# One step of a pipelined DeltaNet loop reordered on four engines, with a convolution tap moved from GpSimd to ScalarE

## The chip, the cores and the metric

The kernel runs on the 8 cores of one Trainium2 chip. Each core takes one batch element and the cores do not talk to each other. The metric is the device time of the slowest core, in microseconds (us). Fewer is better. Engine names follow the profile: PE is TensorE, DVE is VectorE, ACT is ScalarE, POOL is GpSimd, SP is SyncE.

## The reference, cut to what matters

Two layers, each `x + RMSNorm(mixer(RMSNorm(x)))`, with 2048 tokens and 1024 channels per core. Layer 0 is a gated DeltaNet, layer 1 a gated short convolution. The change touches layer 0 alone:

```
proj = h @ w_in                                  # q, k, v: 4096 columns; z: 2048; beta, decay: 32
qkv  = silu(causal_depthwise_conv(qkv, conv_w))  # width 4
q, k = l2_normalize(q), l2_normalize(k)          # 8 key heads, 16 value heads, 128 wide
# per head: chunked gated delta rule
ia = tril(k_beta k^T * decay, -1) + I            # triangular system per chunk, solved for u and w
v_new = u - w S;  o = q_dec S + (q k^T * decay) v_new;  S = S * sd + k_dec^T v_new
o = rms_norm(o, norm_w) * silu(z)                # per head
y = o @ w_out
```

The kernel uses chunks of 128 tokens in place of 64, which leaves the result as it is.

## The kernel before, in words

Layer 0 is a software pipeline of 32 steps. A step `s` covers 256 tokens (two chunks, `cb` 0 and 1) of 4 value heads, so 8 steps go over the tokens for one group of heads and 4 such groups make the 32 steps. The function `pe_slot(s)` and its sisters `act_slot`, `dve_slot` and `pool_slot` write out by hand, for each engine, the order in which the parts of one step are issued. Each engine runs its list strictly in order, and semaphores hold it where data from another engine is missing. In one step five streams are interleaved:

- **Projection and convolution** (`k = s + 4`): four units `4k..4k+3` (q, k and two v heads, 512 tokens each). A unit is 8 matmuls of 512 columns into PSUM bank 0 (`pe_unit`), a copy to `craw` on ACT (`act_cp`), tap 0 of the convolution on POOL (`pool_tap`, L1152) and taps 1 to 3 on DVE (`dve_tap`, L866). Silu of all four units stands at the end of the ACT step, and a square of q and k for their norm. One step later come the column sums by a matmul with ones in f32 (`pe_ones_qk`, L393), logarithm and exponential (`act_qkn`), and the scaling on DVE (`dve_qk`, L879).
- **Inverse of the triangular system** (`p = s + 1`): `pe_kk` (L296 on) forms k k^T, q k^T and k^T. DVE forms `AT`, `N0`, a first factor, `qkm` and `kdec` (L890 to L914). Six doubling levels follow. A level is `pe_q` (L325), `dve_q` (L937), `pe_uv` (L334, L337), `dve_uv` (L949), each waiting for the one before.
- **Recurrence** (`s`), twice per step: `r0`, `x`, `S` and `o` on PE, with ACT copies between and one DVE add for the state.
- **Decay tables** (`s + 2`): `pe_E`, `act_D`, `pe_G`, `act_grow`.
- **Output gate**: the z projection (`pe_z`, 32 matmuls of 256 columns) at the end of the PE step, its silu on ACT, and for step `s - 1` the sum of squares (`pe_ones_o`, L404), logarithm and exponential (`act_on`), and two products of 1024 columns on POOL (`pool_gate`, L1193, L1197), whose result SP stores.

POOL also forms the decayed q and k (L1157) and state (L1187), and issues the weight loads. Steps -4 to -1 fill the pipeline, steps 28 to 32 drain it. In front of them the input is normalized and transposed; after them come the output projection of layer 0 and the whole of layer 1, which the diff leaves as they are.

In the code below `un`, `prep`, `rec` and `dec` say whether a stream has work in this step.

Of the kernel before, what the change touches and what calls it, by code (L numbers as in the profile page):

```python
# [27 lines left out]
def build_program():  # L28
# [20 lines left out]
    with ExitStack() as st:  # L49
        sem = lambda n: st.enter_context(nc.semaphore(n))  # L50

        def alloc(stack, name, shape, dty=F32):
# [342 lines left out]

        def pe_ones_o(pe, s, k, prep):
            pe.wait_ge(o_sq, 2 * s + 2)
            pe.wait_ge(o_ln, s)
            if k < NK:
                pe.wait_ge(j_ln, k + 1)  # L400
            elif prep:
                pe.wait_ge(d_kdec, s + 3)
            for cb in range(2):
                i = pe.matmul(bank(6 + cb), lhsT=onesF[:], rhs=ra[s % 2][:, cb], start=True, stop=True)  # L404
            i.then_inc(o_on, 1)
# [25 lines left out]
        def pe_z(pe, s, half):  # L431
            if s % 8 == 0 and half == 0:
# [1 line left out]
            if half == 0:
                pe.wait_ge(j_cp, min(4 * (s + 5), 4 * NK))
                pe.wait_ge(z_si, max(2 * s - 1, 0))
            else:
                pe.wait_ge(d_S, n_state(2 * s + 1))
                pe.wait_ge(a_x, 2 * s + 2)
# [1 line left out]
            for hh in range(2):
                for kc in range(8):
                    i = pe.matmul(psum[:, 5 * half, hh * 256:(hh + 1) * 256], lhsT=wz[:, 2 * half + hh, kc, :], rhs=hT[:, kc, t0:t0 + 256], start=(kc == 0), stop=(kc == 7))  # L443
            i.then_inc(z_mm, 1)
# [948 lines left out]
```

## Time and profile before

| | us |
|---|---|
| median of 3 runs | 2202.92 (2200.14 to 2203.6) |
| the profiled execution | 2207.9 |
| its span on the slowest core (core 5) | 2206.4 |
| spans of the 8 cores | 2175.4 to 2206.4 |
| PE busy in the span | 1632.3 (74%) |
| DVE busy | 1306.4 (59%) |
| ACT busy | 898.4 (41%) |
| POOL busy | 752.2 (34%) |

The busy shares are means over phases with different limits, so each phase is read by itself. The 32 steps of layer 0 take the span from 198.5 to 1465.7 us; the fill in front of them begins at 148 us. The granted clock of PE is a share of 2.4 GHz; 0.5 is 1.2 GHz.

### The profile page before, as it was taken

The page shows a single profiled execution, that of the slowest core. Times are in us where ns is not written, and L with a number is a line of the kernel's source. Part 1 is how long each engine was busy: PE and PEld are TensorE (multiplying, and loading weights), DVE is VectorE, ACT ScalarE, POOL GpSimd, SP SyncE. Part 2 cuts the span into 40 slices and gives each one's busy share as a digit, 9 for nine tenths or more (in the row PEclk, how much of TensorE's full clock was granted, in tenths as well). Part 3 has the DMA queues.
Part 4 walks back from the last instruction along what each step waited for, and adds up shares of the span by engine and source line. Part 5 has one row for each costly group of instructions (what it writes and reads, how often), then busy time and mean ns, then how long its engine had stood idle before and what let it go on. Part 6 is the DMA issues. An engine that isn't in the chain of part 4 may idle for free.

```text
span 2206.4 us, 36700 instructions; the slowest of 8 cores (2175.4 to 2206.4 us)
## 1 busy us (share of the span) xinstructions
PE 1632.3 (74%) x13012; PEld 932.3 (42%) x13012; DVE 1306.4 (59%) x1483; ACT 898.4 (41%) x1329; POOL 752.2 (34%) x726
## 2 busy tenths in 40 slices
PE   0047767767777677676776776676699999999998
PEld 0023544444444444444544444442344444444443
DVE  1056887777877877878777776512453444434433
ACT  1155545545556455464554554442241111111121
POOL 7003244433534434445334344340003444443200
PEclk9998999989989898999998997677899999999999
DMA  4530004000213002022002002429632455455043
GB/s 58 90 79 1 1 7 48 6 11 6 25 19 36 11 6 25 11 25 26 10 6 30 6 6 35 96 59 191 166 124 20 39 58 58 39 58 58 3 161 124
DMA packets 186081, 101.34 MB, mean 46 GB/s; under 512 B 146480, under 2 KB 171056, under 8 KB 185904
## 3 DMA queue, kind: packets, MB, share of 16 engines
q0 software_dynamic: 121744, 37.82, 17.3%
q1 hardware_dynamic: 64160, 61.18, 9.7%
q8 instruction: 109, 1.79, 0.3%
q14 instruction: 68, 0.56, 0.1%
HBM read 111.63 MB, written 25.17 MB: 62 GB/s over the span
## 4 chain that ended last, share of the span: by engine, by line
PE 48%; DVE 15%; issue 14%; ACT 13%; another core or an unknown queue 4%; SPq 3%; DMA 1%; POOL 1%; DVEq 0%; ACTq 0%; POOLq 0%
PE psum L556 20%; PE psum L530 8%; DVE g_t L866 7%; PE psum L284 5%; PE psum L404 3%; DVE g_Q L937 2%; PE psum L334 2%; SPq L1334 2%; DVE g_qkv L879 2%; PE psum L325 2%; ACT L650 1%; PE psum L337 1%; PE psum L443 1%; ACT g_VU L692 1%
## 5 line engine op out<-in xcount | busy, mean ns | idle before, releaser
L556 PE MATMUL psum<-hT,sc_w 128*128 128x512 bf16 x2048 | 445.4, 381 | 3.5 <-ACT hT L764 3.3
L866 DVE SCALAR_TENSOR_TENSOR g_t<-g_craw,gcw,g_t 128x512 f32<-128x512 f32 x384 | 371.3, 968 | 21.6 <-POOL g_t L1152 12.6
L556 PEld LDWEIGHTS psum<-hT,sc_w 128*128 128x128 bf16 x2048 | 200.6, 98 | 247.5 <-issue 8.8
L1152 POOL TENSOR_SCALAR g_t<-g_craw,gcw 128x512 f32<-128x512 f32 x128 | 100.8, 787 | 598.0 <-ACT g_craw L633 597.9
L284 PE MATMUL psum<-hT,g_w 128*128 128x512 bf16 x1024 | 284.1, 427 | 7.7 <-ACT g_craw L633 7.7
L949 DVE TENSOR_TENSOR g_VU<-g_VU,psum 128x1024 bf16<-128x1024 bf16 x160 | 195.3, 1220 | 152.5 <-PE psum L337 151.5
L530 PE MATMUL psum<-wo,yT 128*128 128x512 bf16 x1024 | 235.9, 394 | 21.9 <-DVE o_tmp L1021 21.9
L334 PE MATMUL psum<-g_VU,g_Q 128*128 128x64 bf16 x1536 | 83.5, 201 | 146.3 <-DVE g_Q L937 145.3
L783 ACT COPY o_tmp<-psum 128x512 f32<-128x512 f32 x64 | 37.5, 587 | 372.0 <-PE psum L556 372.0
L530 PEld LDWEIGHTS psum<-wo,yT 128*128 128x128 bf16 x1024 | 102.5, 101 | 149.5 <-issue 54.8
L325 PE MATMUL psum<-g_VU,g_AT 128*128 128x64 bf16 x1536 | 81.2, 198 | 113.1 <-DVE g_VU L949 90.2
L284 PEld LDWEIGHTS psum<-hT,g_w 128*128 128x128 bf16 x1024 | 103.6, 108 | 130.9 <-issue 59.3
L334 PEld LDWEIGHTS psum<-g_VU,g_Q 128*128 128x128 bf16 x1536 | 71.2, 103 | 205.9 <-issue 204.4
L937 DVE TENSOR_TENSOR g_Q<-psum,maskL 128x512 bf16<-128x512 f32 x160 | 109.8, 686 | 73.3 <-PE psum L325 69.6
L1052 DVE TENSOR_TENSOR sc_cu<-psum,o_tmp 128x512 f32<-128x512 f32 x64 | 44.3, 692 | 179.0 <-ACT o_tmp L783 179.0
L665 ACT ACTIVATE g_x<-psum 128x512 bf16<-128x512 f32 x64 | 38.3, 598 | 261.4 <-PE psum L363 261.4
L1266 POOL TENSOR_SCALAR xt<-sc_cu,sc_cw 128x512 f32<-128x512 f32 x64 | 44.9, 701 | 273.7 <-DVE sc_cu L1052 273.7
L1269 POOL TENSOR_TENSOR yT<-xt 128x512 bf16<-128x512 f32 x64 | 81.0, 1266 | 157.7 <-DVE xt L1060 157.7
L325 PEld LDWEIGHTS psum<-g_VU,g_AT 128*128 128x128 bf16 x1536 | 69.2, 101 | 146.8 <-issue 142.3
L443 PE MATMUL psum<-hT,g_wz 128*128 128x256 bf16 x1024 | 125.6, 277 | 0.2
L633 ACT ACTIVATE g_craw<-psum 128x512 f32<-128x512 f32 x128 | 76.3, 596 | 117.0 <-PE psum L284 117.0
L879 DVE SCALAR_TENSOR_TENSOR g_qkv<-g_s,g_sq 128x512 bf16<-128x512 f32 x64 | 109.0, 1706 | 2.3 <-ACT g_sq L652 2.2
(165 smaller groups left out, 2933.9 us busy)
## 6 DMA issues: line engine op xcount, KB each, us to landing
sc_w<-sc_w_in POOLq DMA_DIRECT2D x64, 256.0 KB, 8.3
xstream<-x SPq DMA_DIRECT2D x16, 512.0 KB, 7.9
g_w<-gdn_w_in POOLq DMA_DIRECT2D x32, 256.0 KB, 8.8
y_scratch<-g_y SPq DMA_DIRECT2D x32, 256.0 KB, 2.4
yT<-y_scratch SPq DMA_DIRECT2D x4, 2048.0 KB, 25.2
xt<-x SPq DMA_DIRECT2D x16, 512.0 KB, 4.3
x_scratch<-xt SPq DMA_DIRECT2D x16, 512.0 KB, 5.0
xt<-x_scratch SPq DMA_DIRECT2D x16, 512.0 KB, 3.4
```

The costliest lines, as they stand in the source:

```text
L284: i = pe.matmul(bank(0), lhsT=gw[:, r, kc, :], rhs=hT[:, kc, nb * 512:(nb + 1) * 512], start=(kc == 0), stop=(kc == 7))
L325: i = pe.matmul(psum[:, 2, a * 64:(a + 1) * 64], lhsT=AT[:, a, :], rhs=lo(VU[p % 2][:, 1, a, :], 1 << lv), start=True, stop=True)
L334: i = pe.matmul(psum[:, 3, a * 64:(a + 1) * 64], lhsT=Qb[:, lv - 1, a, :], rhs=up(VU[p % 2][:, 0, a, :], b), start=True, stop=True)
L443: i = pe.matmul(psum[:, 5 * half, hh * 256:(hh + 1) * 256], lhsT=wz[:, 2 * half + hh, kc, :], rhs=hT[:, kc, t0:t0 + 256], start=(kc == 0), ...
L530: i = pe.matmul(bank(b0 + half), lhsT=(yT[:, j, t * 128:(t + 1) * 128] if l else y0[:, t // 4, j, (t % 4) * 128:(t % 4 + 1) * 128]), rhs=w ...
L556: i = pe.matmul(bank(SCB[m % 2][ty]), lhsT=sw[(4 * j + ty) % NSW][:, kc, :], rhs=hT[:, kc, nb * 512:(nb + 1) * 512], start=(kc == 0), stop ...
L866: i = dve.scalar_tensor_tensor(out=t1[:, e, :], in0=craw[:, e, kk:kk + 512], scalar=gcw[:, kk, j:j + 1], in1=t1[:, e, :], op0=ALU.mult, op ...
L879: dve.scalar_tensor_tensor(out=ring[:, slot3(b), r, :], in0=s1[:, e, :], scalar=(1.0 if e else QSCALE), in1=sq[:, e, :], op0=ALU.mult, op1 ...
L937: i = dve.tensor_tensor(out=dst.rearrange("p (a m) b -> p a m b", a=8), in0=src.rearrange("p (a m b) -> p a m b", a=8, b=b), in1=m, op=ALU ...
L949: i = dve.tensor_tensor(out=v, in0=v, in1=psum[:, 3:5, :].rearrange("p t (m b) -> p t m b", b=b), op=ALU.subtract)
L1152: pool.tensor_scalar(out=t1[:, n % 4, :], in0=craw[:, n % 4, 0:512], scalar1=gcw[:, 0, j:j + 1], scalar2=0.0, op0=ALU.mult, op1=ALU.add).t ...
L1269: pool.tensor_tensor(out=yT[:, j, c0:c0 + 512], in0=st1[m % 2], in1=sg[m % 2], op=ALU.mult).then_inc(c_y, 1)
```

## The change

- **ACT**: the silu of a step's units moves into the next step (`act_silu_qk`, `act_silu_v`) and stands together with the silu of z, ahead of all logarithms and exponentials. `act_cp` issues a second copy of the same PSUM bank, scaled by the last tap's weight, into `t1`.
- **POOL**: `pool_tap` is gone. `pool_gate` is cut from two products over both chunks to four over one chunk each. The decayed q waits for the first factor (`d_V1`). The halo copy is split in two, and the z weights for the next group of heads are loaded one step earlier, ahead of the gate.
- **DVE**: still three taps for each unit, now numbered 0 to 2 on top of ACT's product. The taps of units 2 and 3 move into the next step, into levels 1 to 3; in a step's end one tap stands behind the last level in place of three.
- **PE**: units alternate between banks 0 and 1 and are issued in halves of 4 matmuls between levels; the z projection moves to the first part of the step, in four pieces; `pe_ones_o` is split; the output `o` goes to bank 5, which the recurrence uses too; the last unit stands behind the last level.
- New waits: `pe_r0` and `pe_o` for the reader of bank 5, `pe_ones_qk` for the logarithm of `act_on`, the first two units for the end of the decay set-up, `act_silu_v` for taps of its own step. `mneg` shrinks to one head's mask and is broadcast; `za` is doubled.

```diff
-        def pe_unit(pe, n):
+        def pe_unit(pe, n, part):
-            if n == 0:
-                pe.wait_ge(s_bgdve, 1)
-            pe.wait_ge(j_cp, n)
-            if n % 4 == 0 and s >= 1:
-                pe.wait_ge(z_si, 2 * s - 1)
-            for kc in range(8):
-                i = pe.matmul(bank(0), lhsT=gw[:, r, kc, :], ...
+                if n < 2:
+                    pe.wait_ge(s_bgdve, 4)
+                if n >= 2:
+                    pe.wait_ge(j_cp, n - 1)
+                if e < 2 and s >= 0:
+                    pe.wait_ge(z_si, 2 * s + e + 1)
+            for kc in range(4 * part, 4 * part + 4):
+                i = pe.matmul(bank(n % 2), lhsT=gw[:, r, kc, :], ...
...
         def pe_r0(pe, s, cb):
+            pe.wait_ge(o_oa, g)
...
         def pe_o(pe, s, cb):
-            pe.wait_ge(o_oa, g)
+            if has_next(g):
+                pe.wait_ge(d_S, n_state(g))
-                o = psum[:, 1, hq * 128:(hq + 1) * 128]
+                o = psum[:, 5, hq * 128:(hq + 1) * 128]
...
         def pe_ones_qk(pe, k, prep):
+            if k >= 4:
+                pe.wait_ge(o_ln, k - 3)
...
         def act_cp(act, n):
-            act.activation(out=craw[:, n % 4, 3:515], in_=bank(0), func=AF.Copy).then_inc(j_cp, 1)
+            act.activation(out=craw[:, e, 3:515], in_=bank(n % 2), func=AF.Copy)
+            act.activation(out=t1[:, e, :], in_=bank(n % 2), func=AF.Copy, scale=gcw[:, 3, j:j + 1]).then_inc(j_cp, 1)
...
-        def pool_tap(pool, n):
-            pool.tensor_scalar(out=t1[:, n % 4, :], in0=craw[:, n % 4, 0:512], scalar1=gcw[:, 0, j:j + 1], ...
...
         def pool_gate(pool, s):
-            pool_done(pool.tensor_tensor(out=r[:], in0=r[:], in1=za[:]..., op=ALU.mult))
+            for cb in range(2):
+                pool_done(pool.tensor_tensor(out=r[:, cb], in0=r[:, cb], in1=za[s % 2][:, :, cb, :], op=ALU.mult))
-            pool.tensor_tensor(out=yst[s % 2][:]..., in0=r[:], in1=oa[s % 2][:], op=ALU.mult).then_inc(o_y, 1)
+            for cb in range(2):
+                pool.wait_ge(s_pool, pool_n[0] - 1 + cb)
+                i = pool.tensor_tensor(out=yst[s % 2][:, :, cb * 128:(cb + 1) * 128], in0=r[:, cb], in1=oa[s % 2][:, cb], op=ALU.mult)
+            i.then_inc(o_y, 1)
```

The new orders of a full step, each in the order of issue (`n = 4k` is the first unit of this step, `m = n - 4` the first of the last one, `p = s + 1`, `e = s + 2`; a unit's `0` and `1` are its halves):

```
PE    kk(p), r0(s,0), z0, z1, x(s,0), u1(p), z2, S(s,0), q1, z3, uv1, ones_o(s-1,0), o(s,0),
      q2, ones_o(s-1,1), uv2, unit n, q3, unit n+1 (0), uv3, unit n+1 (1), q4, r0(s,1), uv4,
      ones_qk(k-1), q5, x(s,1), unit n+2 (0), uv5, unit n+2 (1), S(s,1), E(e), q6, o(s,1),
      uv6, G(e), unit n+3
ACT   r0(s,0), x(s,0), u1(p), Sbf(s,0), silu z 0, silu_qk(k-1), silu z 1, cp n, silu_v(k-1),
      o(s,0), on(s-1), cp n+1, r0(s,1), qkn(k-1), x(s,1), cp n+2, D(e), Sbf(s,1), o(s,1),
      grow(e), cp n+3
DVE   AT, N0, V1, qkm, kdec, q1, S(s,0), uv1, tap m+2 (0), tap m+2 (1), q2, tap m+2 (2), uv2,
      tap m+3 (0), tap m+3 (1), q3, tap m+3 (2), uv3, tap n (0), q4, tap n (1), uv4, tap n (2),
      q5, tap n+1 (0), uv5, qk(k-1,0), S(s,1), qk(k-1,1), q6, tap n+1 (1), uv6, tap n+1 (2)
POOL  halo 0, Ssd(s,0), [one weight load], qd(p), kg(p), Ssd(s,1), halo 1, [z weights],
      gate(s-1) in four pieces, [weight loads]
```

Before, the order of DVE behind the last level was `uv6, tap n+3 (1), (2), (3)`, and the PE order ended `..., uv5, o(s,1), G(e), z half 0, q6, z half 1, uv6`, with `ones_qk` ahead of uv1, `ones_o` ahead of uv2, and each unit in one piece.

## Rows read from the trace of the kernel before

**Rows 1.** Windows: length; busy (x) of PE, PEld, DVE, ACT, POOL; PEclk; DMA, GB/s.

```profile
148.00:198.50 50.50, 34.95 (x158) 14.36 (x157) 32.36 (x47) 29.15 (x38) 10.83 (x16) 0.90 0.00 1
...
230.00:262.50 32.50, 26.21 (x298) 17.88 (x296) 27.78 (x34) 17.28 (x26) 10.45 (x11) 0.92 0.01 1
262.50:1338.40 1075.90, 757.29 (x8040) 497.03 (x8037) 846.30 (x888) 583.14 (x808) 440.95 (x409) 0.93 0.13 17
1338.40:1379.30 40.90, 25.92 (x274) 19.09 (x270) 24.75 (x24) 20.14 (x27) 17.12 (x15) 0.75 0.28 42
1379.30:1413.20 33.90, 24.50 (x270) 18.33 (x266) 16.91 (x19) 15.24 (x21) 12.70 (x10) 0.69 0.78 154
1413.20:1465.70 52.50, 34.78 (x331) 24.96 (x328) 18.29 (x21) 24.12 (x33) 12.24 (x7) 0.71 0.04 11
```

**Rows 2.** DVE's groups from 262.5 to 1338.4 us (27 steps).

```profile
L866 DVE SCALAR_TENSOR_TENSOR g_t<-g_craw,gcw,g_t 128x512 f32<-128x512 f32 x324 | 322.2, 994 | 6.0 <-DVE g_t L866 0.5
L949 DVE TENSOR_TENSOR g_VU<-g_VU,psum 128x1024 bf16<-128x1024 bf16 x135 | 164.8, 1220 | 119.5 <-PE psum L337 118.5
L879 DVE SCALAR_TENSOR_TENSOR g_qkv<-g_s,g_sq 128x512 bf16<-128x512 f32 x54 | 98.5, 1824 | 0.0
L937 DVE TENSOR_TENSOR g_Q<-psum,maskL 128x512 bf16<-128x512 f32 x135 | 92.6, 686 | 61.7 <-PE psum L325 58.5
```

**Rows 3.** Timeline, one step: the gate's products and what runs beside them.

```profile
760.96 0.39 PE L334 MATMUL psum<-g_VU,g_Q 128*128 128x64 bf16 x8
...
762.75 2.35 POOL L1193 TENSOR_TENSOR g_ra<-g_ra,g_za 128x1024 f32<-128x1024 f32 x1
762.83 2.81 DVE L879 SCALAR_TENSOR_TENSOR g_qkv<-g_s,g_sq 128x512 bf16<-128x512 f32 x1
...
765.30 2.54 POOL L1197 TENSOR_TENSOR g_y<-g_ra,g_oa 128x1024 bf16<-128x1024 f32 x1 [0.20 <-POOL g_ra L1193]
765.57 2.82 DVE L866 SCALAR_TENSOR_TENSOR g_t<-g_craw,gcw,g_t 128x512 f32<-128x512 f32 x1
...
768.92 0.74 DVE L866 SCALAR_TENSOR_TENSOR g_t<-g_craw,gcw,g_t 128x512 f32<-128x512 f32 x1
...
769.14 0.58 PE L334 MATMUL psum<-g_VU,g_Q 128*128 128x64 bf16 x8 [4.33 <-DVE g_Q L937]
...
770.37 3.62 PE L284 MATMUL psum<-hT,g_w 128*128 128x512 bf16 x8
```

**Rows 4.** Timeline, the first part of the same step.

```profile
740.29 0.39 PE L296 MATMUL psum<-g_qkv 128*128 128x128 bf16 x4
...
741.17 2.46 DVE L866 SCALAR_TENSOR_TENSOR g_t<-g_craw,gcw,g_t 128x512 f32<-128x512 f32 x3
...
743.02 1.89 PE L284 MATMUL psum<-hT,g_w 128*128 128x512 bf16 x8
...
743.54 1.22 DVE L890 TENSOR_TENSOR g_AT<-psum,g_D 128x1024 bf16<-128x1024 f32 x1
...
747.54 1.21 DVE L914 TENSOR_TENSOR g_kdec<-psum,g_kd 128x1024 bf16<-128x1024 bf16 x1
...
749.66 1.94 PE L393 MATMUL psum<-g_sq,onesF 128*128 128x512 f32 x4
```

**Rows 5.** ACT's groups, 262.5 to 1338.4 us.

```profile
L681 ACT ACTIVATE g_oa<-psum,gnw 128x512 f32<-128x512 f32 x54 | 36.8, 682 | 0.0
...
L650 ACT ACT_TABLE_LOAD x27 | 34.6, 1283 | 3.3 <-PE psum L393 2.9
...
L650 ACT ACTIVATE g_sq<-psum 128x1024 f32<-128x1024 f32 x27 | 27.7, 1025 | 0.3
```

**Rows 6.** POOL's groups, 262.5 to 1338.4 us.

```profile
L1152 POOL TENSOR_SCALAR g_t<-g_craw,gcw 128x512 f32<-128x512 f32 x108 | 83.6, 774 | 433.1 <-ACT g_craw L633 433.0
...
L1130 POOL DMA_DIRECT2D g_wz<-gdn_w_in x12 | 10.8, 917 | 0.1
```

**Rows 7.** DVE's timeline in the fill: its first taps.

```profile
153.45 10.31 DVE L866 SCALAR_TENSOR_TENSOR g_t<-g_craw,gcw,g_t 128x512 f32<-128x512 f32 x12
```

More of the change, by code:

```diff
@@ L386, in pe_o, with pe_ones_o @@
             i.then_inc(o_o, 1)
+        def pe_ones_o(pe, s, cb, prep):
+            if cb == 0:
+                pe.wait_ge(o_sq, 2 * s + 2)
+                pe.wait_ge(o_ln, s)
+                if prep:
+                    pe.wait_ge(d_kdec, s + 3)
+            i = pe.matmul(bank(6 + cb), lhsT=onesF[:], rhs=ra[s % 2][:, cb], start=True, stop=True)
+            if cb:
+                i.then_inc(o_on, 1)
         def pe_ones_qk(pe, k, prep):
             pe.wait_ge(j_sq, k + 1)
-            if prep:
+            if k >= 4:
+                pe.wait_ge(o_ln, k - 3)
+            elif prep:
                 pe.wait_ge(d_kdec, k - 1)
@@ L394, in pe_ones_qk @@
             i.then_inc(j_on, 1)
[L396 to L405, printed above, removed]
         def pe_E(pe, p):
@@ L429, in pe_G, with pe_z @@
             i.then_inc(e_G, 1)
[L431 to L432 removed]
+        def pe_z(pe, s, h):
+            half, hh = divmod(h, 2)
+            if h == 0 and s % 8 == 0:
                 pe.wait_ge(s_wz, 64 * (s // 8 + 1))
[L434 to L439, printed above, removed]
+            if hh == 0:
+                pe.wait_ge(j_cp, min(4 * s + 15 + half, 4 * NK))
+                pe.wait_ge(z_si, max(2 * s - 1 + half, 0))
             t0 = (s % 8) * 256
[L441 to L444, printed above, removed]
+            for kc in range(8):
+                i = pe.matmul(psum[:, half, hh * 256:(hh + 1) * 256], lhsT=wz[:, h, kc, :], rhs=hT[:, kc, t0:t0 + 256], start=(kc == 0), stop=(kc == 7))
+            if hh:
+                i.then_inc(z_mm, 1)
         def pe_slot(pe, s):
             p, k, e = s + 1, s + 4, s + 2
+            n = 4 * k
             prep, rec, un, dec = 0 <= p < NSTEP, 0 <= s < NSTEP, k < NK, 0 <= e < NSTEP
+            fin, qn = 1 <= s <= NSTEP, 1 <= k <= NK
             if prep:
@@ L640, in act_silu, with act_silu_v @@
                     act.wait_ge(j_qk, 2 * k)
-                if e == 2 and b >= 3:
-                    act.wait_ge(r_r0, 2 * (2 * b - 4))
-                dst = s1[:, e, :] if e < 2 else ring[:, slot3(b), r, :]
-                act.activation(out=dst, in_=t1[:, e, :], func=AF.Silu).then_inc(j_si, 1)
+                act.activation(out=s1[:, e, :], in_=t1[:, e, :], func=AF.Silu).then_inc(j_si, 1)
             act.wait_ge(j_si, 4 * k + 2)
             act.activation(out=sq[:], in_=s1[:], func=AF.Square).then_inc(j_sq, 1)
+        def act_silu_v(act, k):
+            for e in range(2, 4):
+                q, nb, b, r = unit(4 * k + e)
+                act.wait_ge(j_cv, 4 * k + e + 1)
+                if b >= 3:
+                    act.wait_ge(r_r0, 2 * (2 * b - 4))
+                act.activation(out=ring[:, slot3(b), r, :], in_=t1[:, e, :], func=AF.Silu).then_inc(j_si, 1)
         def act_qkn(act, k):
@@ L964, in dve_slot @@
                 dve_uv(dve, p, 1)
+            if qn:
+                dve_tap(dve, m + 2, 0)
+                dve_tap(dve, m + 2, 1)
+            if prep:
+                dve_q(dve, p, 2)
+            if qn:
+                dve_tap(dve, m + 2, 2)
+            if prep:
+                dve_uv(dve, p, 2)
+            if qn:
+                dve_tap(dve, m + 3, 0)
+                dve_tap(dve, m + 3, 1)
+            if prep:
+                dve_q(dve, p, 3)
+            if qn:
+                dve_tap(dve, m + 3, 2)
+            if prep:
+                dve_uv(dve, p, 3)
+            if un:
+                dve_tap(dve, n, 0)
+            if prep:
+                dve_q(dve, p, 4)
             if un:
@@ L967, in dve_slot @@
             if prep:
-                dve_q(dve, p, 2)
+                dve_uv(dve, p, 4)
             if un:
```

247 lines of the change are left out of this document (115 added, 132 removed).

## The prediction, made before the changed kernel ran

> **What bounds the kernel now.** I read the windows by phase first [rows 1]. Steps 1 to 27 take 1075.9 us, 39.85 us each, half of the span. The four drain steps, the fill and the unchanged phases make up the rest, so the forecast is one about the length of a full step. In a full step DVE is busy for 846.3/27 = 31.3 us and idle for 8.5, ACT is busy for 21.6, and PE runs at a mean clock of 0.93. No engine is full. The reader should see a chain between engines with DVE on most of it.
>
> The same table holds a natural experiment. Step 0, at 230 us, does all the work of a full step except the output gate of a step before it (`pe_ones_o`, `act_on`, `pool_gate`), and it takes 32.5 us. So the gate of the step before costs 7.4 us, although POOL, which does its products, is mostly idle.
>
> Next I read DVE's groups [rows 2] for where its 31.3 us go. A tap costs 994 ns on average and the scaling L879 costs 1824, while a tap with nothing beside it takes 0.74 [rows 3]. If both were clean, DVE would save 324 x 0.254 + 54 x 1.084 = 141 us, 5.2 us per step. Its idle time stands almost wholly in the level chain, 118.5 us ahead of `dve_uv` and 58.5 ahead of `dve_q`.
>
> Then the timeline of one step shows why [rows 3]. POOL's two products run from 762.75 to 767.84. The scaling issued at 762.83 lasts 2.81 us and the tap at 765.57 lasts 2.82: each ends about half a microsecond after POOL's product. Both DVE instructions read two tensors in SBUF. `dve_q` of level 4 stands behind them in the list, so PE waits 4.33 us for it, and the eight matmuls of the next unit then take 3.62 us in place of 1.89 [rows 3, 4]: PE is at its lower level, 1.2 GHz, after that wait. The gate's 7.4 us are mostly this: about 4.2 us of stretched DVE work, 1.7 of slow unit, and the 1.94 us of column sums in front of a level.
>
> The last view is the start of a step [rows 4]. `kk` is on PE at 740.29, but DVE starts `AT` at 743.54, since three chained taps (2.46 us) stand ahead of it.
>
> **The change part by part.** I lay the new step out from these rows, with zero at `kk`; a hand-over between engines takes 0.1 to 0.15 us.
>
> *Start.* One tap in place of three stands behind the last level, so `AT` starts at 0.5, and `kdec` ends at 5.7 (743.54 to 748.75 in [rows 4] is 5.2). PE puts two pieces of z between `r0` and `x`, which is 1.9 us by the unit with the same number of columns [rows 4]; this delays `u1` to 3.4, hidden behind `V1`, `qkm` and `kdec`. `q1` goes out at 6.0, and DVE has done `q1` at 7.2 and the state at 7.8. In the step before, `q1` on DVE started 9.1 us after `kk`; now 6.5.
>
> *Levels 1 to 4.* A level is `dve_q` 0.69, `dve_uv` 1.22 [rows 2] and about 0.6 to 0.7 of PE for each, in whose gaps a tap of 0.74 to 0.82 fits. `uv1` 8.1 to 9.3, two taps to 10.8, `q2` to 11.5, `uv2` 12.4 to 13.6, two taps to 15.1, `q3` to 15.8, a tap, `uv3` 16.7 to 17.9, a tap, `q4` to 19.3, a tap, `uv4` 20.15 to 21.4. PE's whole unit of 1.89 stands in front of `q3` and its halves behind `q3` and `uv3`; DVE's taps cover them. If that cover were gone, each level would show 0.95.
>
> *Where the new waits bite.* `act_silu_v` needs the third tap of unit 3, ready at 16.6. Behind it in ACT's list are `o` of chunk 0 (two passes, 1.2), the table load of 1.28 and the logarithm of 1.03 [rows 5], so the banks for `ones_qk` are free at 21.0. `ones_qk` takes 1.94 [rows 4], hence `q5` on PE comes at 23.0 instead of 21.5. This is the one new stall on the path, 1.5 us; behind it PE queues `q5`, `x` and two half units. The other new waits are met early: bank 5 is read by 18.5, when `r0` of chunk 1 comes up; the z silu is done at 10.4, before the first unit.
>
> *Levels 5 and 6.* `q5` 23.4 to 24.1, `uv5` 25.7 to 26.9, the two scalings and the state to 29.0, `q6` to 29.7, `uv6` 30.5 to 31.2. PE then does `G` and the last unit until 32.8, where the next `kk` starts. The last tap ends at 32.0, and `grow` before that, so both are covered.
>
> *ACT's second copy* is 108 instructions like L681, 0.68 us each [rows 5]: 73 us, 2.7 per step; ACT goes from 21.6 to 24.3 us busy. On the path it costs nothing as laid out, because in front of the q/k logarithm it stands beside `ones_qk` (cover 1.1 us), and elsewhere beside levels. Without that cover it is 2.7 us per step. The table loads stay at two per step.
>
> *POOL* loses 108 taps of 0.77 us, 3.1 per step [rows 6]. The products keep their total of 4.9 us [rows 3], in pieces of 1.2. `qd` and `kg` start after `V1` and end at 8.1, beside DVE work that reads PSUM. The gate runs from 22 to 27, where DVE has a tap, a tap of the next unit and a scaling. The first two wait in gaps that exist anyway; one piece caught in front of the scaling costs up to 1.2 us. No row shows the gate in pieces: the lower bound is 0, the upper 4.9 (each piece holds an instruction on the path). I take 1.2, since only one of the three has no gap behind it. The z weights, four issues of 0.92 [rows 6], now stand ahead of the gate in 3 steps, and move it back by 3.7 us there: under 4 us in all, left out. SP's list is the same; its store waits for the same gate.
>
> At this place the Trainium skill speaks against a large gain. Its page "SBUF — State Buffer", section "Who interferes with whom", says that DVE and GpSimd share one pair of ports, that a DVE instruction with two SBUF inputs contends with a GpSimd instruction that reads SBUF, and that whoever starts first keeps the pair for its whole length. The trace agrees with it here: 2.81 and 2.82 us beside the gate's products, 0.74 without [rows 3]. By that rule alone the same locked time could fall on DVE again.
>
> *Sum for a step:* 32.8 + 1.2 = 34.0 us. PE's longest wait in the layout is some 1.5 us, so I count full clock. Bounds: 32.5, the step without any gate [rows 1], and 36.4, with two more of the gate's pieces on the path. Saved: 27 x 5.85 = 158 us, bounds 93 and 198.
>
> *Fill* (148 to 198.5). DVE works 32.4 of 50.5 us. Two banks remove the wait of each unit for the copy of the one before. But the first units now wait for the end of the decay set-up, just before the first taps at 153.45 [rows 7], up to 5.5 us after they could start. Bounds: +5.5 and -12 (DVE back to back behind the later start). I take -6, the middle of the two kinds of stall. *Step 28* (40.9 us) still has taps and scalings but no units. Step 29, without either, takes 33.9. Bounds 0 to -7, taken -5. *Steps 30 to 32*: z leaves the end of the step, where it delays the last column sums, and comes to stand in front of `x`, at a clock of 0.7 [rows 1]; -4 to +4, taken -2. The small edits (`mneg`, split halo, `za` doubled) I set at nothing: each is under 0.2 us or changes an address.
>
> Sum: 158 + 6 + 5 + 2 = 171 us off the profiled execution's 2207.9, so 2037. That execution lies 5 us above the median of the runs, so **2032 us** for a median.
>
> **The rivals.**
>
> *The lock comes back in pieces.* Each of the four products holds a DVE instruction on the path: 4.9 in place of 1.2, a step of 37.7, and 2207.9 - 27 x 2.15 - 13 - 5 = 2132. For it: the taps stand on both sides of every level, so DVE has an instruction to be held almost always. Against: POOL issues at most one piece before a held DVE instruction gets its turn, and gaps of 0.6 to 1.5 us lie behind most taps. The Trainium skill's page named above would give this time.
>
> *ACT's list comes on the path.* From `act_silu_v` on ACT has no slack: if the tap it waits for is 2 us late, all of `o`, `on`, `ones_qk`, `q5` is 2 us late, and a step takes 36: 2207.9 - 104 - 13 - 5 = 2086. For it: 1.5 us of this chain are on the path already. Against: the tap's place is early, and ACT idles 18 us per step.
>
> *The gate is hidden completely.* Step 32.5, as step 0 shows: 1992. Against: step 0 has no gate anywhere, and the new step has the scalings beside it.
>
> *Slower.* ACT's idle of 18.3 us per step (492.8/27 by [rows 1]) is all waiting for others. If the moved silu, the second copy and the waits on bank 5 keep that idle, because each in-order wait now holds work others need, the step is 18.3 + 24.3 = 42.6, 74 us more in 27 steps; with 13 saved in fill and drain and the 5 us, 2264. It decides from ACT idling over 15.6 us per step. The layout gives 9.7.
>
> That the change does not do what it says (banks still serial) finds nothing for it in the diff.
>
> **How the numbers follow.** Chances: the forecast, steps of 33 to 35.3 us (2005 to 2067), 0.53; ACT on the path 0.18; the lock in pieces 0.13; the gate hidden 0.12; slower 0.04. The range takes the forecast, ACT's case and the hidden gate, which is 0.83, with the bounds of the step, the fill and the drain (2097 and some 13 more at the upper end), and stops short of the whole lock: 1985 to 2110. A difference of 0.2%, 4.4 us, is about what this kernel's measurement can tell from no change; no case lies there but a mixture, so faster 0.95, same 0.01, slower 0.04.
>
> **What would show it.** Steps of about 34 us in the window of steps 1 to 27, and DVE busy near 27 us in each; L879 under 1.2 us on average and taps under 0.85; no wait of PE for `dve_q` over 2 us and a clock over 0.97 there; `AT` 0.6 us after `kk`'s start; the longest new wait on `ones_qk`, for the logarithm of `act_on`. The prediction is wrong if L879 and the taps keep their means, if PE waits for ACT's copies, or if the clock stays at 0.93.

## The result, and the profile after

The changed kernel takes 1977.93 us (median of 4 runs, 1970.16 to 1983.94) against 2201.53 for the kernel before beside it (median of 4). The ratio is 0.8988, with a 95% interval from 0.8944 to 0.9031. The prediction of 2032 us had the direction and the place, and saved too little: 1978 lies below its lower end of 1985. Executions in which some cores ran at a lower granted clock than in the others are left out of every number here, as is a first one of the narrow gate in the new order (2135.05 us), with a clock of 0.83 on all cores.

The profiled execution takes 1970.16 us on its slowest core, core 6, against 2207.9. The windows by phase show where the 237.7 us are; columns as in [rows 1], phases cut at the same instructions.

```profile
123.40:181.40 58.00, 39.83 (x289) 19.99 (x290) 30.74 (x49) 36.96 (x51) 8.08 (x11) 0.82 0.00 1
...
212.00:244.20 32.20, 25.49 (x295) 16.72 (x293) 26.63 (x33) 21.67 (x32) 6.47 (x11) 0.95 0.01 2
244.20:1116.20 872.00, 719.28 (x8035) 461.82 (x8035) 740.17 (x888) 645.72 (x916) 368.64 (x399) 0.98 0.16 21
1116.20:1148.00 31.80, 21.18 (x267) 15.75 (x268) 22.64 (x27) 20.60 (x28) 14.54 (x14) 0.89 0.13 24
1148.00:1230.40 82.40, 57.49 (x588) 42.47 (x589) 34.71 (x39) 37.84 (x51) 28.00 (x24) 0.73 0.42 82
```

| phase | before | after | saved | forecast |
|---|---|---|---|---|
| up to the first matmul of the decay set-up | 137.9 | 123.4 | 14.5 | 0 |
| from there to `kk` of step -1 | 60.6 | 58.0 | 2.6 | 6 |
| steps -1 and 0 | 64.0 | 62.8 | 1.2 | 0 |
| steps 1 to 27 | 1075.9 | 872.0 | 203.9 | 158 |
| step 28 | 40.9 | 31.8 | 9.1 | 5 |
| steps 29 to 32 | 86.4 | 82.4 | 4.0 | 2 |
| the rest, and outside the span | 742.2 | 739.8 | 2.4 | 0 |

The first line is not the change: in the profiled execution of before the same point lies between 115.9 and 146.0 us on the 8 cores, and in the one after between 118.3 and 124.5. It follows the load of the input: ACT's first reads of `x` wait for their DMA there, up to 81.4 us at a time in the one execution and 67.7 in the other. What the change saved is the step: 872.0/27 = 32.30 us in place of 39.85, where 34.0 was forecast. DVE is busy for 740.2/27 = 27.4 us in a step instead of 31.3, and PE's clock is 0.98 instead of 0.93.

DVE's groups over steps 1 to 27 answer to [rows 2]; taps, the two halves of a level, the scaling, and `AT`:

```profile
L894 DVE SCALAR_TENSOR_TENSOR g_t<-g_craw,gcw,g_t 128x512 f32<-128x512 f32 x324 | 264.5, 816 | 6.0 <-DVE g_t L894 0.5
L977 DVE TENSOR_TENSOR g_VU<-g_VU,psum 128x1024 bf16<-128x1024 bf16 x135 | 164.9, 1221 | 35.7 <-PE psum L341 35.0
L965 DVE TENSOR_TENSOR g_Q<-psum,maskL 128x512 bf16<-128x512 f32 x135 | 92.9, 688 | 46.7 <-PE psum L329 43.7 <-issue 0.3
L907 DVE SCALAR_TENSOR_TENSOR g_qkv<-g_s,g_sq 128x512 bf16<-128x512 f32 x54 | 52.1, 969 | 0.0
...
L918 DVE TENSOR_TENSOR g_AT<-psum,g_D 128x1024 bf16<-128x1024 f32 x27 | 33.1, 1225 | 32.9 <-PE psum L300 32.9
```

Two things stand here. The scaling falls from 1824 to 969 ns and the tap from 994 to 816, while the operations that read PSUM keep their lengths. And the wait ahead of `dve_uv` falls from 118.5 to 35.0 us; that ahead of `dve_q` falls less, from 58.5 to 43.7, and those 43.7 us are 27 waits of up to 2.8 us, one in each step, 1.6 on average. The waits on PE and DVE for the same 27 steps (total, times, longest) name it:

```profile
PE psum L338 <- DVE g_Q L965: 62.1, 81, 1.4
...
DVE g_Q L965 <- PE psum L329: 43.7, 27, 2.8
...
PE psum L408 <- ACT g_ra L706: 20.5, 27, 1.0
```

PE waits for `dve_q` no more than 1.4 us at a time, where [rows 3] had 4.33. The column sums `ones_qk` (L408) wait for the logarithm of `act_on` (L706) in every step, and `q5` stands behind them. The timeline of one step from 632.67 us (`kk`) on, cut to `AT`, `q1`, `uv4` and what follows it:

```profile
633.24 1.23 DVE L918 TENSOR_TENSOR g_AT<-psum,g_D 128x1024 bf16<-128x1024 f32 x1 [1.11 <-PE psum L300]
...
638.56 0.69 DVE L965 TENSOR_TENSOR g_Q<-psum,maskL 128x512 bf16<-128x512 f32 x1
...
652.61 1.22 DVE L977 TENSOR_TENSOR g_VU<-g_VU,psum 128x1024 bf16<-128x1024 bf16 x1 [0.22 <-PE psum L341]
...
653.27 3.64 PE L408 MATMUL psum<-g_sq,onesF 128*128 128x512 f32 x4 [0.76 <-ACT g_ra L706]
...
654.48 2.49 POOL L1214 TENSOR_TENSOR g_ra<-g_ra,g_za 128x512 f32<-128x512 f32 x2 [5.17 <-ACT g_ra L708]
...
656.93 2.95 POOL L1219 TENSOR_TENSOR g_y<-g_ra,g_oa 128x512 bf16<-128x512 f32 x2
...
657.25 0.69 DVE L965 TENSOR_TENSOR g_Q<-psum,maskL 128x512 bf16<-128x512 f32 x1 [2.75 <-PE psum L329]
...
657.86 0.89 DVE L894 SCALAR_TENSOR_TENSOR g_t<-g_craw,gcw,g_t 128x512 f32<-128x512 f32 x1
```

`AT` starts 0.57 us after `kk`, where [rows 4] had 3.25. The gate's first two products (654.48 to 656.97) run while DVE waits 2.75 us for `q5`: the gate and the one new stall fall on the same time.

This is one of 9 steps of the 27 in which the column sums take 3.45 to 3.65 us (long sums). In the other 18 they take 1.95 us (short sums), the wait for `q5` is about 1.1 us, and part of the gate meets DVE's work. Such a step, from the gate's first product on:

```profile
622.37 2.50 POOL L1214 TENSOR_TENSOR g_ra<-g_ra,g_za 128x512 f32<-128x512 f32 x2 [5.31 <-ACT g_ra L708]
623.46 0.69 DVE L965 TENSOR_TENSOR g_Q<-psum,maskL 128x512 bf16<-128x512 f32 x1 [1.07 <-PE psum L329]
...
624.06 1.35 DVE L894 SCALAR_TENSOR_TENSOR g_t<-g_craw,gcw,g_t 128x512 f32<-128x512 f32 x1
...
624.82 2.96 POOL L1219 TENSOR_TENSOR g_y<-g_ra,g_oa 128x512 bf16<-128x512 f32 x2
...
625.69 1.22 DVE L977 TENSOR_TENSOR g_VU<-g_VU,psum 128x1024 bf16<-128x1024 bf16 x1 [0.27 <-PE psum L341]
...
626.83 1.50 DVE L907 SCALAR_TENSOR_TENSOR g_qkv<-g_s,g_sq 128x512 bf16<-128x512 f32 x1
```

A tap (1.35 us) and the first scaling (1.50) are held. Behind the tap DVE still waits 0.27 us for `uv5`, so the tap delays nothing; behind the scaling it does not wait.

### The profile page after: what moved, and what is told of

It reads as the page before. It is cut to its first block, busy times and chain, and to the rows that moved or that the text cites. A ratio compares the mean times of both kernels' runs of the same rounds, so it can differ in the third digit from the quotient of the medians.

```text
span 1968.6 us, 36761 instructions; the slowest of 8 cores (1945.5 to 1968.6 us)
## 1 busy us (share of the span) xinstructions
PE 1578.3 (80%) x13012; PEld 890.4 (45%) x13012; DVE 1190.2 (60%) x1483; ACT 968.1 (49%) x1455; POOL 665.0 (34%) x718
## 4 chain that ended last, share of the span: by engine, by line
PE 55%; issue 14%; ACT 11%; DVE 10%; SPq 5%; DMA 3%; DVEq 0%; ACTq 0%; POOL 0%; POOLq 0%
PE psum L569 23%; PE psum L543 9%; DVE g_t L894 4%; PE psum L444 4%; PE psum L287 4%; DMA xstream<-x 2%; PE psum L338 2%; PE psum L408 2%; SPq L1353 2%; ACT L706 2%; DVE g_Q L965 2%; ACT g_VU L712 2%; ACT g_ra L706 2%; PE psum L341 1%; PE psum L329 1%
## 5 line engine op out<-in xcount | busy, mean ns | idle before, releaser
L894 DVE SCALAR_TENSOR_TENSOR g_t<-g_craw,gcw,g_t 128x512 f32<-128x512 f32 x384 | 309.3, 807 | 17.8 <-ACT g_t L649 9.3
L287 PE MATMUL psum<-hT,g_w 128*128 128x512 bf16 x1024 | 256.2, 386 | 5.5 <-DVE g_VU L861 5.0
L543 PE MATMUL psum<-wo,yT 128*128 128x512 bf16 x1024 | 228.5, 385 | 21.0 <-DVE o_tmp L1050 21.0
L338 PE MATMUL psum<-g_VU,g_Q 128*128 128x64 bf16 x1536 | 78.0, 194 | 101.0 <-DVE g_Q L965 74.8
L1167 POOL COPY g_halo<-g_craw 128x6 f32<-128x6 f32 x48 | 9.8, 204 | 395.7 <-DVE g_t L894 395.7
L1214 POOL TENSOR_TENSOR g_ra<-g_ra,g_za 128x512 f32<-128x512 f32 x64 | 80.2, 1274 | 171.3 <-ACT g_ra L708 171.3
L338 PEld LDWEIGHTS psum<-g_VU,g_Q 128*128 128x128 bf16 x1536 | 61.1, 98 | 164.8 <-issue 160.6
L287 PEld LDWEIGHTS psum<-hT,g_w 128*128 128x128 bf16 x1024 | 91.0, 99 | 91.5 <-issue 16.9
L444 PE MATMUL psum<-hT,g_wz 128*128 128x256 bf16 x1024 | 130.8, 277 | 0.0
L780 ACT ACTIVATE junk<-psum 128x1024 bf16<-128x1024 f32 x32 | 32.7, 1023 | 157.9 <-PE psum L543 150.3
```

Source lines behind the costliest of these rows:

```text
L287: i = pe.matmul(bank(n % 2), lhsT=gw[:, r, kc, :], rhs=hT[:, kc, nb * 512:(nb + 1) * 512], start=(kc == 0), stop=(kc == 7))
L338: i = pe.matmul(psum[:, 3, a * 64:(a + 1) * 64], lhsT=Qb[:, lv - 1, a, :], rhs=up(VU[p % 2][:, 0, a, :], b), start=True, stop=True)
L444: i = pe.matmul(psum[:, half, hh * 256:(hh + 1) * 256], lhsT=wz[:, h, kc, :], rhs=hT[:, kc, t0:t0 + 256], start=(kc == 0), stop=(kc == 7))
L543: i = pe.matmul(bank(b0 + half), lhsT=(yT[:, j, t * 128:(t + 1) * 128] if l else y0[:, t // 4, j, (t % 4) * 128:(t % 4 + 1) * 128]), rhs=w ...
L894: i = dve.scalar_tensor_tensor(out=t1[:, e, :], in0=craw[:, e, kk:kk + 512], scalar=gcw[:, kk, j:j + 1], in1=t1[:, e, :], op0=ALU.mult, op ...
L1214: pool_done(pool.tensor_tensor(out=r[:, cb], in0=r[:, cb], in1=za[s % 2][:, :, cb, :], op=ALU.mult))
```

## The experiments

In each, the 27 steps are the time from `kk` of step 1 to `kk` of step 28 on the slowest core of its profiled execution; the cores of one execution differ by 0.3 us per step at most, and by 0.5 in the kernel with whole units.

**The gate at an eighth of its width, in the old order.** From step 2 on both products take 16 of 128 columns; the rest of the gated output is left out. Everything else is the kernel before.

```diff
-            pool_done(pool.tensor_tensor(out=r[:], in0=r[:], in1=za[:]..., op=ALU.mult))
+            w = 128 if s < 2 else 16
+            pool_done(pool.tensor_tensor(out=r[:, :, :, 0:w], in0=r[:, :, :, 0:w], in1=za[:]...[:, :, :, 0:w], op=ALU.mult))
...
+            pool.tensor_tensor(out=yst[s % 2]...[:, :, :, 0:w], in0=r[:, :, :, 0:w], in1=oa[s % 2][:, :, :, 0:w], ...
```

> The kernel before with POOL's two gate products cut to 16 of 128 columns per head from step 2 on (the rest of the gated output is left out, so y is not the reference's there). Steps 1 to 27 took 39.85 us in the kernel before. If the products' hold on DVE and the slow unit behind it make up most of the gate's price, as the prediction has it (4.2 + 1.7 us), a step takes 33.5 to 34.5 us. Rival: the price is the column sums and ACT's logarithm and exponential; then a step stays at 38 us or more.

Measured: 2062.74 us (before beside it 2214.07), 27 steps in 933.2 us, 34.56 each: just above the 34.5 of the first expectation, far from the 38 of its rival. Its window and DVE's taps and scalings:

```profile
267.30:1200.50 933.20, 707.77 (x8041) 472.49 (x8038) 749.55 (x888) 582.77 (x808) 350.86 (x409) 0.98 0.14 19
```

```profile
L866 DVE SCALAR_TENSOR_TENSOR g_t<-g_craw,gcw,g_t 128x512 f32<-128x512 f32 x324 | 272.2, 840 | 6.0 <-DVE g_t L866 0.5
...
L879 DVE SCALAR_TENSOR_TENSOR g_qkv<-g_s,g_sq 128x512 bf16<-128x512 f32 x54 | 51.0, 945 | 0.0
```

So the products on POOL cost 5.3 us of an old step, although POOL was not full. DVE's busy time falls by (846.3 - 749.6)/27 = 3.6 us and PE's by (757.3 - 707.8)/27 = 1.8, together 5.4: the two parts that the prediction read from [rows 3] as 4.2 and 1.7. The column sums of the gate and ACT's part of it are still there; the remaining 2.1 of the 7.4 us by which step 0 is shorter would be theirs, which was not tried.

**The same width in the new order.** The same cut, made in the four pieces.

```diff
+            w = 128 if s < 2 else 16
...
+                pool_done(pool.tensor_tensor(out=r[:, cb, :, 0:w], in0=r[:, cb, :, 0:w], in1=za[s % 2][:, :, cb, 0:w], op=ALU.mult))
...
+                i = pool.tensor_tensor(out=yst[s % 2][:, :, cb * 128:cb * 128 + w], in0=r[:, cb, :, 0:w], in1=oa[s % 2][:, cb, :, 0:w], ...
```

> The same kernel as a_gate_eighth, taken again, since the granted clock of all eight cores was 0.83 in that run (0.95 to 0.96 in the others). Theory 1 (the gate runs inside DVE's wait for level 5, so its own cost on the path is next to nothing): a step of 31.6 to 32.3 us. Rival (the prediction's 1.2 us are on the path): 31.1 us or less.

Measured: 1978.35 us, 27 steps in 858.0 us, 31.78 each on the slowest core and 31.55 to 31.78 on the eight: the lower end of the higher expectation. Taps and scalings are now clean:

```profile
L894 DVE SCALAR_TENSOR_TENSOR g_t<-g_craw,gcw,g_t 128x512 f32<-128x512 f32 x324 | 253.4, 782 | 6.0 <-DVE g_t L894 0.5
...
L907 DVE SCALAR_TENSOR_TENSOR g_qkv<-g_s,g_sq 128x512 bf16<-128x512 f32 x54 | 37.5, 700 | 0.0
```

Beside 32.30 the gate still costs 0.5 to 0.7 us of a new step. Of the 7.55 us that a step became shorter, 4.6 to 4.8 are therefore the gate's (5.3 less 0.5 to 0.7), and the 2.8 to 3.0 between 34.56 and 31.55 to 31.78 are the rest of the new order. The device time does not show the gain, since two cores of this execution had their input only at 150.8 and 156.1 us.

The number of steps with long column sums differs between the two kernels (6 to 10 of 27 on a core with the whole gate, 0 to 6 here), so like is best compared with like. Over all eight cores, steps with short sums (1.95 us) take 32.09 us with the gate and 31.53 with the narrow one. Of their difference, 0.56 us, the first scaling is the source: it takes 1.52 us beside the gate and 0.74 beside the narrow one. In steps with long sums the gate is over before the scaling, which takes 0.68 in both kernels, and the step is not longer with the gate (32.70) than with the narrow one (32.83).

**The cut alone, in the old order.** The kernel before with the gate in four products over one chunk each.

```diff
+            for cb in range(2):
+                pool_done(pool.tensor_tensor(out=r[:, cb], in0=r[:, cb], in1=za[:, :, cb, :], op=ALU.mult))
...
+            for cb in range(2):
+                pool.wait_ge(s_pool, pool_n[0] - 1 + cb)
+                i = pool.tensor_tensor(out=yst[s % 2][:, :, cb * 128:(cb + 1) * 128], in0=r[:, cb], in1=oa[s % 2][:, cb], op=ALU.mult)
```

> The kernel before with the gate's two products cut into four, nothing else. Theory 1 (place): in this order DVE's list has a scaling and a tap back to back where the gate runs, so the pieces hold DVE as long as before and a step stays above 39 us. Theory 2 (pieces): DVE gets its turn after half the time, the stretch of 5.2 us falls by half and PE's wait with it, and a step takes 36 to 37.5 us.

Measured: 2138.71 us, 27 steps in 990.7 us, 36.7 each: 3.2 us less than before, as the second expectation has it.

```profile
L866 DVE SCALAR_TENSOR_TENSOR g_t<-g_craw,gcw,g_t 128x512 f32<-128x512 f32 x324 | 305.0, 941 | 6.0 <-DVE g_t L866 0.5
...
L879 DVE SCALAR_TENSOR_TENSOR g_qkv<-g_s,g_sq 128x512 bf16<-128x512 f32 x54 | 69.2, 1282 | 0.0
```

Where DVE has work beside the gate, the size of a product counts, as the scaling at 1282 in place of 1824 ns shows: a shorter product lets the held instruction in earlier. Taps and scalings still take (305.0 + 69.2) - (272.2 + 51.0) = 51.0 us more than beside the narrow gate, 1.9 per step.

**The gate whole, in the new order.** The changed kernel with the two products over both chunks put back.

```diff
-            for cb in range(2):
-                pool_done(pool.tensor_tensor(out=r[:, cb], in0=r[:, cb], in1=za[s % 2][:, :, cb, :], op=ALU.mult))
+            pool_done(pool.tensor_tensor(out=r[:], in0=r[:], in1=za[s % 2][:].rearrange("p h c i -> p c h i"), op=ALU.mult))
...
-            for cb in range(2):
-                pool.wait_ge(s_pool, pool_n[0] - 1 + cb)
-                i = pool.tensor_tensor(out=yst[s % 2][:, :, cb * 128:(cb + 1) * 128], in0=r[:, cb], in1=oa[s % 2][:, cb], op=ALU.mult)
-            i.then_inc(o_y, 1)
+            pool.tensor_tensor(out=yst[s % 2]..., in0=r[:], in1=oa[s % 2][:], op=ALU.mult).then_inc(o_y, 1)
```

> The changed kernel with the gate in two products again, nothing else. Its steps 1 to 27 take 32.3 us. Theory 1 (place): the gate runs while DVE waits for the matmul of level 5, so its size matters little and a step takes 32.2 to 32.7 us. Theory 2 (pieces): a product twice as long catches the tap or the scalings behind it and a step takes 33.3 us or more.

Measured: 1966.9 us, 27 steps in 865.9 us, 32.07 each, a little below both expectations.

```profile
L894 DVE SCALAR_TENSOR_TENSOR g_t<-g_craw,gcw,g_t 128x512 f32<-128x512 f32 x324 | 269.3, 831 | 6.0 <-DVE g_t L894 0.5
...
L907 DVE SCALAR_TENSOR_TENSOR g_qkv<-g_s,g_sq 128x512 bf16<-128x512 f32 x54 | 48.0, 892 | 0.0
```

The cut that saves 3.2 us in the old order saves nothing in the new one; whole, the step is 0.2 us shorter. The same two products that cost 5.3 us of an old step cost 0.3 to 0.5 of a new one (32.07 less 31.55 to 31.78): what counts is what DVE does beside them.

**The gate later.** The changed kernel, with `pool_gate` held until level 5 of the step is done.

```diff
+                if prep:
+                    pool.wait_ge(d_uv, 6 * p + 5)
                 pool_gate(pool, s - 1)
```

> The changed kernel with the gate, still in four pieces, made to wait until level 5 of the inverse is done on DVE, some 5 us later. Theory 1 (place): out of DVE's wait it falls on the two scalings and the last two taps, which hold level 6 and the next step, and a step takes 33.5 to 35 us. Theory 2 (pieces): a quarter of the gate never holds DVE for long, and a step takes 32.7 us or less.

Measured: 2006.82 us, 27 steps in 890.5 us, 32.98 each, 0.7 more than in the changed kernel. The products now reach into the next step, and taps take 875 ns on average (283.5 us in place of 264.5). That lies between the two expectations: the place matters, and this wrong place costs 0.7 us, not the 1.2 and more of the higher one. Nor does it bring the old price back: late, the gate costs 1.2 to 1.4 us (32.98 less 31.55 to 31.78), while the same four pieces cost 2.1 in the old order (36.69 less 34.56). The place inside the wait for `q5` is thus only a part of the gain; that the rest comes from the spread of taps and scalings between the levels is argued, and the whole products in the late place were not run.

**The new stall removed.** `act_on`'s logarithm goes ahead of `o`'s two copies in ACT's list, its exponential stays, and PE issues `r0` of chunk 1 behind `ones_qk`.

```diff
-            if rec:
-                pe_r0(pe, s, 1)
             if prep:
                 pe_uv(pe, p, 4)
             if qn:
                 pe_ones_qk(pe, k - 1, prep)
+            if rec:
+                pe_r0(pe, s, 1)
...
+            if fin:
+                act_on_ln(act, s - 1)
             if rec:
                 act_o(act, s, 0)
             if fin:
-                act_on(act, s - 1)
+                act_on_exp(act, s - 1)
```

> The changed kernel with act_on cut in two, its logarithm put ahead of the eviction of o, and r0 of chunk 1 put behind ones_qk on PE. The banks for ones_qk come free 1.2 us earlier. Theory 1 (the wait of ones_qk for that logarithm is on the path, as the prediction has it): a step takes 31.0 to 31.7 us, unless the gate, whose cover shrinks, takes some back. Rival (the chain of the recurrence through r0 and x of chunk 1 is as long): 32.0 us or more.

Measured: 1969.07 us (before beside it 2207.99), 27 steps in 860.8 us, 31.88 each, between the two expectations.

```profile
L899 DVE SCALAR_TENSOR_TENSOR g_t<-g_craw,gcw,g_t 128x512 f32<-128x512 f32 x324 | 275.1, 849 | 6.0 <-DVE g_t L899 0.5
...
L970 DVE TENSOR_TENSOR g_Q<-psum,maskL 128x512 bf16<-128x512 f32 x135 | 92.8, 687 | 19.3 <-PE psum L329 16.4 <-issue 0.3
L912 DVE SCALAR_TENSOR_TENSOR g_qkv<-g_s,g_sq 128x512 bf16<-128x512 f32 x54 | 59.5, 1106 | 0.0
```

The wait for `q5` falls from 43.7 to 16.4 us, 1.0 us per step, but the step is only 0.4 shorter. Taps and scalings take (275.1 + 59.5) - (264.5 + 52.1) = 18.0 us more, 0.67 per step: with the wait goes the cover of the gate. Half of the 0.4 is that the long column sums are gone too: beside the 32.09 us of the steps with short sums, the gain is 0.2.

**Both: the stall removed and the gate whole.**

> a_ln_first (31.9 us per step) with the gate in two products (a_gate_whole alone: 32.05). In a_ln_first the wait for level 5 fell by 1.0 us per step, but taps and scalings were stretched by 0.67 more, so the gate lost its cover. Theory 1 (place): with less cover the longer products hold DVE more, and a step takes 31.8 to 32.2 us, so the two gains do not add. Rival (they are separate): 31.7 us or less.

Measured: 27 steps in 854.7 us, 31.66 each: 0.64 less than in the changed kernel, the sum of 0.42 and 0.23 by the two alone. The two edits add up, so the lower of the two expectations holds, by its edge. In 4 runs the time is 1980.42 us (1962.27 to 1991.06), against 1973.7 and 1990.85 for the changed kernel run again beside it; the ratios to before are 0.8983 (0.889 to 0.9076) and 0.8989 (0.8892 to 0.9086). On the device the two can't be told apart. The trace says why: the 17 us that the steps give are cut by longer steps -1 and 0 (65.5 us on its slowest core in place of 62.8) and a longer step 28 (35.9 in place of 31.8), and the core that is slowest had its input at 146.7 us.

**The changed kernel again.**

> The changed kernel as it is, beside the one above on the same chip: a step of 32.2 to 32.4 us, a ratio to the kernel before of 0.89 to 0.905.

Measured: 871.9/27 = 32.29 us per step on its slowest core, 32.19 to 32.30 on the eight.

**More work on ACT.** The changed kernel with a third copy out of PSUM in `act_cp`, 352 columns, into a buffer that nobody reads.

```diff
+            if n:
+                act.wait_ge(j_cp, n)
+            act.activation(out=extra[:], in_=bank(n % 2)[:, 0:352], func=AF.Copy)
             act.activation(out=craw[:, e, 3:515], in_=bank(n % 2), func=AF.Copy)
```

> The changed kernel with a third copy out of PSUM in each act_cp, 352 columns into a scratch tile that nothing reads: some 0.4 us more of ACT per unit, 1.6 per step. Theory 1 (ACT's copies are covered): a step grows by at most 0.5 us, to 32.8. Rival (ACT's list from the v silu to the q/k exponential is the path): it grows by 0.4 us for each copy in that list, to 33.1 us or more.

Measured: 1972.89 us, 27 steps in 870.3 us, 32.23 each. The copies are there and cost nothing:

```profile
L651 ACT ACTIVATE g_extra<-psum 128x352 bf16<-128x352 f32 x108 | 49.6, 460 | 67.6 <-PE psum L288 67.0
```

1.84 us more of ACT work per step stay beside the path. Half a microsecond ahead of each copy to `craw` delays nobody.

**The last tap back on POOL.** The changed order, with `t1` formed by POOL from `craw` instead of by ACT's second copy.

```diff
-            act.activation(out=t1[:, e, :], in_=bank(n % 2), func=AF.Copy, scale=gcw[:, 3, j:j + 1]).then_inc(j_cp, 1)
...
+            pool.tensor_scalar(out=t1[:, n % 4, :], in0=craw[:, n % 4, 3:515], scalar1=gcw[:, 3, j:j + 1], ...).then_inc(j_t0, 1)
```

> The changed kernel with the last tap back on POOL (from craw) in place of ACT's second copy. Theory 1 (ACT's copy is covered, as the prediction has it, and a POOL tap holds a DVE tap beside it): a step takes 32.6 to 33.8 us. Rival (the copy of 0.68 us, four per step, is partly on the path): 31.8 us or less.

Measured: 2008.67 us (before beside it 2207.99; several cores had their input only after 150 us), 27 steps in 875.6 us, 32.43 each, 0.1 more. Neither expectation holds: in the new order the move of the tap to ScalarE is worth next to nothing by itself, as the eight cores take 32.28 to 32.48 us here and 32.18 to 32.33 in the changed kernel.

**Units whole.** The changed kernel with units `n+1` and `n+2` in one piece each.

```diff
             if un:
                 pe_unit(pe, n + 1, 0)
+                pe_unit(pe, n + 1, 1)
             if prep:
                 pe_uv(pe, p, 3)
-            if un:
-                pe_unit(pe, n + 1, 1)
...
```

> The changed kernel with units n+1 and n+2 issued whole behind q3 and q5, in place of a half there and a half behind uv3 and uv5. By the layout uv3 and uv5 each come up to 0.95 us later: a step takes 33.2 to 34.2 us. Rival (DVE's taps cover a whole unit too): 32.6 us or less.

Measured: 2010.95 us, 27 steps in 900.0 us, 33.33 each on the slowest core, 1.0 more, and 32.8 to 33.0 on the seven others, which lies between the two expectations. The group of the column sums `ones_qk` of this kernel:

```profile
L408 PE MATMUL psum<-g_sq,onesF 128*128 128x512 f32 x108 | 87.8, 960 | 17.6 <-ACT g_ra L704 17.6
```

and of the changed kernel:

```profile
L408 PE MATMUL psum<-g_sq,onesF 128*128 128x512 f32 x108 | 67.5, 759 | 20.5 <-ACT g_ra L706 20.5
```

Four of them take 3.25 us a step (87.8/27) in place of 2.50, and PE's clock over the 27 steps is 0.94, not 0.98. The half units are worth 0.5 to 1.0 us, in two ways. Of the 216 steps of the eight cores 145 have long column sums, in place of 64. And on the slowest core `uv5` starts 1.0 us later in steps with short sums (26.10 against 25.11) and 1.35 later in the others (27.47 against 26.12), while `uv3` starts as before. The steps with short sums are only 0.2 us longer by it (32.31 against 32.08), as the gate is now over before the scalings; those with long sums are 0.85 longer (33.57 against 32.72).

## Why the prediction was right, and where it was wrong

**Right: what bound the kernel.** The prediction put the gate's 7.4 us down to DVE instructions held by POOL's products, to the slow unit behind them and to the column sums. The narrow gate in the old order gives 5.3 us for the first two, where the prediction had 5.9. On the lock itself, the Trainium skill's page "SBUF — State Buffer", section "Who interferes with whom", says that a DVE instruction with two SBUF inputs contends with a GpSimd instruction that reads SBUF, and that one with at most one SBUF input, outside DVE's two-port modes, does not. The trace agrees: the scaling, with two, takes 1824 ns beside the gate and 945 beside the narrow one in the old order, and 969 against 700 in the new; `dve_q`, which reads PSUM and one SBUF tensor, takes 686 to 688 in all four.

**Right for the most part: the layout up to `uv5`.** Mean starts after `kk` over the 27 steps, worked out from the timeline, beside those forecast: `AT` 0.56 (0.5), `q1` 5.89 (6.5), `uv1` 7.62 (8.1), `uv3` 16.47 (16.7), `uv4` 19.94 (20.15), `q5` 23.44 (23.4), `uv5` 25.45 (25.7), `uv6` 30.28 (30.5), next `kk` 32.30 (32.8). The new stall stands where it was put, on `ones_qk` for `act_on`'s logarithm; removing it saves 1.0 us of waiting, where 1.5 was forecast. DVE's busy time (27.4 for near 27), the means (969 and 816 ns for under 1.2 us and 0.85), the clock (0.98 for over 0.97) and PE's longest wait for `dve_q` (1.4 for under 2) are as forecast. That `q5` comes out at the forecast 23.4 is luck: two errors cancel. The column sums start at 20.58, not 21.0, so `q5` starts at 22.9 in the 18 steps in which they take 1.95 us; in the 9 others it starts at 24.5, since the layout counted full clock and the sums there run at the lower level. Those nine steps are 0.6 us longer (32.72 against 32.08), 0.2 of the mean step.

**Wrong: "Sum for a step: 32.8 + 1.2 = 34.0".** Both terms were too large.

The gate's term of 1.2 was the price of one whole piece, caught in front of the scaling. The place was right: in steps with short sums the first scaling is the held instruction that costs something. But by the prediction's own times the scaling comes at 26.9 and the gate ends at 27, so that only the end of a piece was left to wait for. Measured, the gate ends at 27.2 and the scaling is issued at 26.25 in those steps; it loses 0.8 us and the step 0.56; in the 9 other steps the step loses nothing. By the means over 27 steps the term is 0.5 to 0.7. The rest of the gate is covered as forecast, by the stall of 1.5 us and by gaps: a held DVE instruction costs nothing while DVE would have waited anyway. Removing the wait shows the other side of it, since DVE's stretch then grows by 0.67 us.

The layout without the gate was meant to be 32.8 and is 31.55 to 31.78; 31.55 is the core on which all column sums are short. There the stretch up to `q5` is 0.5 shorter (22.90 for 23.4). It begins at the start: `q1` on PE needs only `V1` and runs beside `kdec`, so DVE takes up `q1` right behind `kdec`. From `uv5` to `q6` it takes 2.9 us for 3.3 (25.14 to 28.08), from `q6` to `uv6` 1.3 for 1.5, and from `uv6` (29.42) to the next `kk` 2.1 for 2.3.

Together the two terms are 1.7 us in 27 steps, 46 us: 158 + 46 = 204, and most of the 54 us by which the median was missed.

**Wrong: the lower bound.** 32.5 us was taken from step 0 as "the step without any gate". But step 0 of the old kernel still has the old start, with `AT` behind three taps and the unit; the new order saves 2.8 to 3.0 us there and between the levels, gate or not. A bound taken from a step in the old order did not bound a step in the new one.

**Mis-sized: fill and drain.** The fill saved 2.6 where 6 was taken. The first unit starts 15.4 us after the decay set-up's first matmul in place of 10.2, so the new wait costs 5.2, near its upper bound of 5.5, and the time from the first unit to `kk` of step -1 falls from 50.5 to 42.6, 7.9 less. Step 28 gave 9.1 for 5 on this core (31.8 to 34.3 us on the eight, after 40.5 to 40.9) and the drain 4.0 for 2. That the gate lies on a DVE that idles there too is argued, not shown.

**The rivals.** The lock in pieces (37.7 us) did not come: pieces or whole, most of the gate lies where DVE waits. Even in the old order, where DVE has work beside it, the four pieces cost 2.1 us, not 4.9. ACT on the path (36 us) did not come either, and the third copy costs nothing. The gate hidden completely comes nearest, with 32.5 us, though the gate is not hidden completely and that time came from the wrong step. The slower rival asked for ACT to idle over 15.6 us a step; it idles (872.0 - 645.7)/27 = 8.4. The move of the tap, the most visible edit, is nearly neutral: 2.7 us of ACT work a step are added and 3.1 of POOL's taken away, both off the path.

**Open.** A version with the stall removed and the gate whole has steps of 31.66 us, but its gain is not resolved on the device, and why its steps -1, 0 and 28 are longer was not tried. The 2.8 to 3.0 us that the new order saves apart from the gate were not taken apart by runs; the earlier `AT` (0.56 for 3.26 us after `kk`) is the likely main part.

## What to carry to other kernels

When one engine's work holds another's, look first for the time in which the other waits anyway, and put it there: in the new order 4.6 to 4.8 of the gate's 5.3 us are gone, and the size of the pieces no longer counts. In a layout by hand, price a held instruction by what is left of the other engine's run when it is issued, by the layout's own times, and not by a whole instruction. A stall and a contention that fall on the same stretch are one cost, not two: 1.0 us less of the one gave 0.4 us of step. And a step of the old order is no bound for a step of the new one, unless everything that the order changes is in it.

## What was not expected

The four column sums `ones_qk` take 1.95 us in 18 of the 27 steps and 3.45 to 3.65 in the other 9, with the same wait ahead of them: 0.77 us in the step with 1.95 us, 0.76 in the one shown with 3.64. What decides between the two clock levels there is open. With no wait ahead of them, after the logarithm was moved, their group is 53.0/27 = 1.96 us per step, so the excess of the long sums, (67.5 - 53.0)/27 = 0.54 us per step, went with the wait (3 of 216 steps of the eight cores still have long sums).

POOL's products over one chunk stretch too: they take 1276 ns (first) and 1495 (second) in the changed kernel and 1489 and 1713 in the old order, cut, where DVE has more to do beside them. That DVE holds them in turn is a reading that was not tried; the whole products take the same in both orders (2347 and 2546 ns old, 2371 and 2529 new).
